# Gate projections as seven block products, with the weight-block sums made in a DRAM scratch

**Profile.** How to read it: one execution, slowest core, us unless ns; L and a number is a source line. 1 busy time by engine, 2 the same in 40 slices (tenths; PEclk the granted TensorE clock), 3 DMA queues, 4 the chain that set the end, 5 groups by cost and what they waited for, 6 DMA issues and landing times.

```text
span 835.4 us, 10178 instructions
## 1 busy us (share of the span) xinstructions
PE 819.5 (98%) x4111; PEld 696.8 (83%) x4111; DVE 503.1 (60%) x556; ACT 348.7 (42%) x393; POOL 20.8 (2%) x30
## 2 busy tenths in 40 slices
PE   7999999999999999999999999999999999999994
PEld 7989988899888888888888889888888888888883
DVE  3647645567364424414428685885669566957698
ACT  4549343494335223232225025653545345435430
POOL 1100100000001000000000010000000000000000
PEclk9999999999999999999999999999999999999998
DMA  9541313313113323323723407017301810270002
GB/s 311 194 151 52 101 51 101 101 50 100 51 58 97 111 89 100 100 100 100 301 100 93 159 4 250 1 51 252 101 0 51 302 51 0 81 272 1 0 1 100
DMA packets 68215, 87.52 MB, mean 105 GB/s; under 512 B 1581, under 2 KB 51798, under 8 KB 68182
## 3 DMA queue, kind: packets, MB, share of 16 engines
q1 hardware_dynamic: 68182, 87.06, 31.0%
HBM read 84.96 MB, written 2.10 MB: 104 GB/s over the span
## 4 chain that ended last, share of the span: by engine, by line
PE 94%; DVE 4%; issue 1%; DMA 1%; DVEq 0%; SPq 0%; ACT 0%
PE bank L1267 30%; PE bank L1268 30%; PE bank L1269 30%; DVE two L1167 1%; PE bank L1437 1%; DVE two L1179 1%; DMA two<-in_mem_dram 1%; PE bank L1479 0%; PE bank L1431 0%; PE bank L1402 0%; PE bank L1547 0%; PE bank L1294 0%; DVE two L1184 0%; DVE w_lo L760 0%; DVE decay L1173 0%
## 5 line engine op out<-in xcount | busy, mean ns | idle before, releaser
L1267 PE MATMUL bank<-x_hi,w_hi 128*128 128x512 f32 (+1 forms) x704 | 268.5, 381 | 0.0
L1269 PE MATMUL bank<-x_hi,w_lo 128*128 128x512 f32 (+1 forms) x704 | 267.2, 380 | 0.0
L1268 PE MATMUL bank<-x_lo,w_hi 128*128 128x512 f32 (+1 forms) x704 | 267.2, 380 | 0.0
L755 DVE TENSOR_TENSOR w_lo<-raw,w_hi 128x2048 fp32r<-128x2048 f32 x40 | 91.4, 2290 | 107.7 <-ACT w_hi L473 107.4
L1269 PEld LDWEIGHTS bank<-x_hi,w_lo 128*128 128x128 f32 x704 | 132.4, 188 | 25.1
L1267 PEld LDWEIGHTS bank<-x_hi,w_hi 128*128 128x128 f32 x704 | 132.4, 188 | 24.7
L1268 PEld LDWEIGHTS bank<-x_lo,w_hi 128*128 128x128 f32 x704 | 132.5, 188 | 24.4
L1267 PE MATMUL bank<-w_hi,y_hi 128*128 128x512 f32 (+1 forms) x320 | 121.5, 380 | 0.4 <-DVE two L1167 0.4
L1269 PE MATMUL bank<-w_hi,y_lo 128*128 128x512 f32 (+1 forms) x320 | 121.1, 379 | 0.0
L1268 PE MATMUL bank<-w_lo,y_hi 128*128 128x512 f32 (+1 forms) x320 | 121.1, 378 | 0.0
L473 ACT ACTIVATE w_hi<-raw 128x2048 fp32r<-128x2048 f32 x40 | 76.4, 1915 | 41.5 <-PE bank L1269 36.8
(11 more groups left out here) (180 smaller groups left out, 834.6 us busy)
## 6 DMA issues: line engine op xcount, KB each, us to landing
raw<-in_w_in_dram SPq DMA_DIRECT2D x28, 1024.0 KB, 5.0
raw<-in_w_up_dram SPq DMA_DIRECT2D x16, 1024.0 KB, 8.8
small<-in_w_down_dram SPq DMA_DIRECT2D x12, 1024.0 KB, 7.0
raw<-in_w_branch_dram SPq DMA_DIRECT2D x6, 1024.0 KB, 5.0
raw<-in_w_o_dram SPq DMA_DIRECT2D x4, 1024.0 KB, 5.1
raw<-in_w_down_dram SPq DMA_DIRECT2D x4, 1024.0 KB, 4.7
two<-in_x_dram SPq DMA_DIRECT2D x2, 1024.0 KB, 11.4
small<-in_w_mem_v_dram SPq DMA_DIRECT2D x2, 1024.0 KB, 12.0
```

Of the source, the lines that this page charges most:

```text
L755: dve.tensor_tensor(w_lo[:, slot, :], raw[:, r, :], w_hi[:, slot, :].bitcast(F32), ALU.subtract)\
L1267: pe.matmul(dst, a[0], b[0], start=first, stop=False, skip_group_check=goes_on)
L1268: pe.matmul(dst, a[0], b[1], start=False, stop=False, skip_group_check=goes_on)
L1269: return pe.matmul(dst, a[1], b[0], start=False, stop=last, skip_group_check=goes_on)
```

**Starting point.**

- median of 3 runs: 836.59 us (835.17 to 837.24)
- the profiled execution: 837.19 us, its span 835.4 us
- TensorE busy: 819.5 us, 98% of the span
- VectorE, ScalarE, GpSimd busy: 60%, 42%, 2%
- granted TensorE clock: 0.993
- chain that ended last: 94% TensorE, 4% VectorE
- DMA: 87.52 MB, mean 105 GB/s; 31% of the 16 engines' time

**Reference program.**

```python
proj = jnp.einsum('bsd,dc->bsc', x, w_in)
cb, cc, ch, hq, hf, hi, hg, mq, ga, gb, gc = jnp.split(proj, split_idx, axis=-1)
...
merged = (jax.nn.sigmoid(ga + b_ga) * jnp.einsum('bsw,wd->bsd', y_a, w_branch[0])
          + jax.nn.sigmoid(gb + b_gb) * jnp.einsum('bsw,wd->bsd', y_b, w_branch[1])
          + jax.nn.sigmoid(gc + b_gc) * jnp.einsum('bsw,wd->bsd', y_c, w_branch[2]))
mixed = jnp.einsum('bsd,de->bse', merged, w_o)
x = _layer_norm(ALPHA * x + mixed, ln1_g, ln1_b)

h = jnp.square(jax.nn.relu(jnp.einsum('bsd,df->bsf', x, w_up)))
x = _layer_norm(ALPHA * x + jnp.einsum('bsf,fd->bsd', h, w_down), ln2_g, ln2_b)
```

**Modification.** Each gate (1024 by 1024 weights) becomes seven products of blocks of 512 inputs, 512 features and 256 tokens (`m1` to `m7`), between the two branch slabs `b0` and `b1`. Four of the seven take a sum of weight blocks. ScalarE copies three of the results out of PSUM (two of them negated), VectorE adds three others to them, and four sums of blocks of x are made once. The weight sums, for the three gates and for the MLP's four groups, are no longer made by VectorE: GpSimd issues transfers that copy blocks into a scratch in DRAM and others that add blocks to it, and the slabs are loaded from there. A gate now has nine slabs. The MLP's loads go in order through five buffers. The loops over gates are unrolled.

```diff
-S_GATE, N_GATE = S_PROJ + 2 * N_PROJ, 6
+S_GATE, N_GATE = S_PROJ + 2 * N_PROJ, 9
...
+SUMS = ("m5", "m7", "m6", "m4")
+BLOCK_OF = dict(m1=(1, 1), m3=(2, 2), m2=(2, 1))
+RING = 5
+
+
+FIRST_GATE = ("m1", "m2", "b0", "b1", "m6", "m7", "m4", "m5", "m3")
+LATER_GATE = ("m1", "m2", "m6", "m7", "m4", "b0", "m5", "m3", "b1")
+X_BANK, Y_BANK, Z_BANK, BRANCH_BANK = 6, 4, 0, 2
+GATE_BANK = dict(m1=X_BANK, m6=X_BANK, m7=X_BANK, m4=X_BANK, m5=Y_BANK, m3=Y_BANK, m2=Z_BANK)
...
+        def four(buf):
+            return buf.rearrange("p (k t) -> p k t", k=4)
...
+        x11, x21 = (slice(0, 4), slice(0, 256)), (slice(0, 4), slice(256, 512))
+        x12, x22 = (slice(4, 8), slice(0, 256)), (slice(4, 8), slice(256, 512))
+        m5_sum, m7_sum = four(two[:, 0, :]), four(small[:, 4096:5120])
...
+        def sum_of(q, name):
+
+            return block_sums[q, SUMS.index(name)]
+
+        def block_of(q, k, n):
+            if q >= 3:
+                return down_block(q - 3, k, n)
+            at = COL["gate"] + q * D + (n - 1) * WID
+            return win[:, 4 * (k - 1):4 * k, at:at + WID]
+
+        def gate_acc(name, t):
+            return bank[GATE_BANK[name] + t // 2][:, (t % 2) * 256:(t % 2 + 1) * 256]
+
+        def gate_bank(name, u):
+            return bank[GATE_BANK[name] + u]
 
         def as_block(buf):
             return buf.rearrange("p (k c) -> p k c", k=PAIRS)
...
-            with sp.Fori(0, 3) as i:
-                for h in range(2):
-                    for j in range(2):
-                        load(i * N_GATE + (S_GATE + 3 * h + j), (3 * h + j) % 2,
-                             win[:, :, ds(i * D + (COL["gate"] + h * WID + j * 256), 256)], KD)
-                    load(i * N_GATE + (S_GATE + 3 * h + 2), (3 * h + 2) % 2,
-                         wbr[:, ds(i * HEADS, HEADS), h * WID:(h + 1) * WID], HEADS)
-
-            sp.wait_ge(branch_split, 8)
+            def gate_load(i, name):
+                s = gate_slab(i, name)
+                if name[0] == "b":
+                    h = int(name[1])
+                    load(s, s % 2, wbr[:, i * HEADS:(i + 1) * HEADS, h * WID:(h + 1) * WID], HEADS)
+                elif name in SUMS:
+                    sp.wait_ge(sums_made, 96 * (i + 1))
+                    load(s, s % 2, as_block(sum_of(i, name)), PAIRS)
+                else:
+                    load(s, s % 2, block_of(i, *BLOCK_OF[name]), PAIRS)
+
...
+            sp.wait_ge(merge_done, 2 * KD + 4)
+            sp.wait_ge(gate_done, gate_made(2, "m5", 1))
             sp.dma_start(resid, x_t).then_inc(x_again, 16)
+            out_load(3)
             for n, v in enumerate((ln1_g, ln1_b, ln2_g, ln2_b)):
                 sp.dma_start(ln_par[:, n, :], v.to_broadcast((P, D))).then_inc(ln_landed, 16)
...
+            def ring_load(s, to, src):
...
-                    sp.wait_ge(slab_lo, down_slab(g - 1, "m7") + 1)
-                sp.dma_start(as_block(raw_b), down_block(g, 2, 2)).then_inc(b_landed, 16)
-                if g == 0:
+                elif n == 4:
                     sp.wait_ge(x1_ready, 2 * TB)
                 else:
-                    sp.wait_ge(sums_made, 4 * g)
-                sp.dma_start(as_block(raw_c), down_block(g, 1, 2)).then_inc(c_landed, 16)
-                up_load(g, 2)
-                up_load(g, 3)
-                direct(g, 4, down_block(g, 2, 1), PAIRS)
+                    sp.wait_ge(slab_lo, s - RING + 1)
+                sp.dma_start(to, src).then_inc(ring_landed[n % RING], 16)
...
+            def sums_begin(g):
+
+                for name, k, n in (("m5", 1, 1), ("m7", 2, 2), ("m6", 1, 1), ("m4", 2, 1)):
+                    for part in (slice(0, 2), slice(2, 4)):
+                        pool.dma_start(as_block(sum_of(g, name))[:, part], block_of(g, k, n)[:, part])\
+                            .then_inc(sum_begun[name], 16)
+
+            def sums_add(g):
+
+                for name in ("m5", "m7"):
+                    pool.wait_ge(sum_begun[name], 32 * (g + 1))
+                    for part in (slice(0, 2), slice(2, 4)):
+                        pool.dma_start(as_block(sum_of(g, name))[:, part], block_of(g, 1, 2)[:, part],
+                                       accum_op=ALU.add).then_inc(sums_made, 16)
+                pool.wait_ge(sums_made, 96 * g + 64)
+                pool.wait_ge(sum_begun["m6"], 32 * (g + 1))
+                pool.dma_start(sum_of(g, "m6"), sum_of(g, "m7"), accum_op=ALU.add,
+                               max_dma_last_dim=8192).then_inc(sums_made, 16)
+                pool.wait_ge(sums_made, 96 * g + 80)
+                pool.wait_ge(sum_begun["m4"], 32 * (g + 1))
+                pool.dma_start(sum_of(g, "m4"), sum_of(g, "m6"), accum_op=ALU.add,
+                               max_dma_last_dim=8192).then_inc(sums_made, 16)
...
-
-            pool.wait_ge(branch_split, 8)
-            pool.memset(merged, 0.0).then_inc(merge_done, 1)
+                sums_begin(half)
+            for q in range(6):
+                sums_add(q)
+                if q < 4:
+                    sums_begin(q + 2)
 
...
+            def gate_hi(s):
+
+                n = s - S_GATE
+                if n < 4:
+                    act.wait_ge(tile_done, OUT_ROUND * MAIN - 2 * (3 - n))
+                else:
+                    act.wait_ge(gate_done, 4 * (n - 3))
+                act.wait_ge(slab_landed[s % 2], s * 8 - (16 + 8 * (s % 2)))
+                act.activation(w_hi[:, s % 4, :], raw[:, s % 2, :], ACT.Copy).then_inc(slab_hi, 1)
+
+            def ahead(i, name):
+                gate_hi(gate_slab(i, name) + 3)
+
+            def gate_copies(i, name):
+
+                to = dict(m1="z11", m6="z12", m7="z22")[name]
+                for u in range(2):
+                    act.wait_ge(gate_done, gate_made(i, name, u))
+                    if i and name != "m7":
...
+                    act.activation(gate_pair(to, u), gate_bank(name, u), ACT.Identity, scale=1.0 if name == "m1" else -1.0)\
+                        .then_inc(gate_copied, 1)
+
+            def gate_opens(i, name):
+
+                for t in range(4):
+                    if name == "z21":
+                        act.wait_ge(gate_done, gate_made(i, "m4", t // 2))
+                    else:
+                        act.wait_ge(gate_summed, summed(i, name, t // 2))
+                    src = gate_acc("m4", t) if name == "z21" else gate_half(name, t)
+                    n = i * KD + (0 if name[2] == "1" else 4) + t
+                    act.activation(gate_half(name, t), src, ACT.Sigmoid, bias=par[:, n:n + 1]).then_inc(gate_opened, 1)
...
+            def branch_copy(h, c):
+                act.wait_ge(gate_done, gate_made(0, "b%d" % h, c))
+                act.activation(merged[:, 4 * h + c, :], bank[BRANCH_BANK + c % 2], ACT.Copy).then_inc(branch_kept, 1)
...
+            for i in range(1, 3):
+                if i == 1:
+                    gate_opens(0, "z12")
+                ahead(i, "m1")
+                gate_copies(i, "m1")
+                ahead(i, "m2")
+                gate_copies(i, "m6")
+                ahead(i, "m6")
+                gate_copies(i, "m7")
+                ahead(i, "m7")
+                gate_opens(i, "z11")
+                ahead(i, "m4")
+                gate_opens(i, "z21")
+                ahead(i, "b0")
+                ahead(i, "m5")
+                gate_opens(i, "z22")
+                ahead(i, "m3")
+                gate_opens(i, "z12")
+                ahead(i, "b1")
+                if i == 2:
...
+            def gate_sums(i, z):
+
+                name, came = dict(z11=("m2", "m1"), z22=("m5", "m7"), z12=("m3", "m6"))[z]
+                for u in range(2):
+                    dve.wait_ge(gate_copied, copied(i, came, u))
+                    dve.wait_ge(gate_done, gate_made(i, name, u))
+                    dve.tensor_tensor(gate_pair(z, u), gate_pair(z, u), gate_bank(name, u), ALU.add)\
+                        .then_inc(gate_summed, 1)
+
+            def gate_merge(i, f):
+                for c in range(4):
+                    k = 4 * f + c
+                    row = merged[:, k, :].rearrange("p (a t) -> p a t", a=2)
+                    g = gate_tile(f, c)
+                    dve.wait_ge(gate_opened, opened(i, "z12" if f else "z21", c))
+                    if i == 0:
+                        dve.wait_ge(branch_kept, k + 1)
+                        dve.tensor_tensor(row, row, g, ALU.mult).then_inc(merge_done, 1)
+                    else:
+                        dve.wait_ge(gate_done, gate_made(i, "b%d" % f, c))
+                        src = bank[BRANCH_BANK + c % 2].rearrange("p (a t) -> p a t", a=2)
+                        dve.tensor_tensor(g, g, src, ALU.mult).then_inc(branch_read, 1)
+                        dve.wait_ge(merge_done, KD * (i - 1) + k + 1)
+                        dve.wait_ge(branch_read, KD * (i - 1) + k + 1)
+                        dve.tensor_tensor(row, row, g, ALU.add).then_inc(merge_done, 1)
 
             def merged_parts(h):
```

(267 more changed lines are left out.)

89 lines of the change are left out of this document (50 added, 39 removed).

**Effect.** New time over old: 1.041, so slower.

The changed kernel is slower: 871.55 us (median of 6 runs, 869.38 to 873.01) against 836.91 us (6 runs, 835.17 to 838.61). The ratio is 1.041, 95% interval 1.0397 to 1.0424. The profiled execution has a span of 870.9 us against 835.4 us before, 35.5 us more.

What follows compares the result with a forecast made beforehand. The prediction took TensorE, busy throughout at full clock, to bound the gates. From 836.6 us it took 9.6 us for narrower matmuls and added 6 us of waits: 833.0 us, range 826 to 847.

Steps and rivals of the forecast that it cites:

- the term for added waits: Gates: TensorE waits at the branch slabs, which now have two PSUM banks, add together about 6 us.
- The pair at the second branch slab: `b1`, tile 2's bank: waits of about 1.2 us in the second gate, some 3.8 us in the last.
- The pair at the first branch slab: `b0` of the two later gates: the same chain without the split costs TensorE about 0.6 us each.
- every slab as already landed: Gates: a raw buffer's 11.5 us fits load (5.0 us) and both splits (4.2 us), with background scratch transfers perhaps barely.
- The gain: Gates on TensorE: 576 matmuls of 512 columns (130.6 us) become 1008 of 256 columns (121.0 us), saving 9.6 us.
- The risk that was named: Gates: transfers sharing DMA engines make loads 9 us, losing some 15 us, ending at 848 us; slower outcome given 0.30.
- VectorE's sums in the MLP were off the path: MLP: VectorE's weight sums did not hold up the kernel, so dropping them gives nothing.

**Why the prediction was wrong.**

The forecast was 833.0 us, range 826 to 847; the kernel took 871.55 us.

- **The main cause.** The changed kernel's queues on ScalarE and VectorE put the preparation of a slab ahead of the copy, sum or merge that frees a PSUM bank. With nothing but that order mended, all transfers kept, the kernel took 837.13 us: the order costs 34.4 us. It does so in two parts: TensorE idles 34.7 us in six places (5.1 us with the order mended), and behind the long ones it runs at half clock, with the starts of 512-column matmuls 0.43 us apart instead of 0.23 us.
- **The step that failed** is the term for added waits, put at 6 us in all and measured at 34.7 us. The prediction named the waits that having only two PSUM banks brings at the two branch slabs of the later gates. The pair at the second branch slab it priced by its chain (high part, low part, in the last gate a split of four tiles, merge) at 1.2 and 3.8 us, and they took 1.76 and 4.18 us. The pair at the first branch slab it priced by the same chain at 0.6 us each, and they took 6.17 and 7.07 us. Two waits of the first gate it put at nothing: 5.46 us for the copy of the first branch tile, and 10.0 us before `m3`, where the sum that frees the bank stood behind a slab and four merges. These four make 28.7 of the 34.7 us, and all four have a load in their chain.
- **Why it failed.** The prediction took every slab as already landed, since a raw buffer has 11.5 us for a load of 5.0 us and splits of 4.2 us. But a load begins only when the low part of an earlier slab has freed the buffer, and the high part of that slab waits in its turn behind a copy of a finished product. The chain before the wait of 6.17 us is copy 0.5, high 1.9, low 2.3, load, high 1.9, low 2.2, merge 0.7 us: 9.5 us, and the load. With a load of 5 us (transfers left out) it took 14.6 us, with one of 7.64 us 17.3 us, where TensorE had 11.2 us of its own work.
- **A term that was missing** is the clock. Summed over the gates, the starts of the matmuls lie 11.1 us further apart than the waits and their undisturbed distance (0.2267 and 0.120 us) explain, against 1.3 us in the kernel that has neither transfers nor the bad order: about 9.8 us. The prediction counted no half-clock matmuls behind a wait.
- **The gain was right.** It was put at 9.6 us, from 256-column matmuls that start 0.120 us apart (not half of 0.2267 us). Without transfers and with the order mended, the kernel took 828.03 against 836.98 us, 8.95 us less. The account of the changed kernel closes: -9.6 + 34.7 + 9.8 = 34.9 us, with 35.5 us between the spans.
- **The risk that was named** for the slower side, transfers that share the DMA engines with the loads, is real and was over-sized: put at 15 us with loads of 9 us, it measured 8.4 us in the changed kernel and 9.1 us with the order mended, with loads of about 7 us. It did not decide the outcome: with the transfers left out and the order kept, the kernel still took 863.19 us. Between 262 and 480 us GpSimd's software queue took 46.0% and the hardware queue 41.8% of the engines' time:

```profile
q0 software_dynamic: 6803, 21.67, 46.0%
q1 hardware_dynamic: 10532, 31.74, 41.8%
```

  The Trainium skill, page "DMA: Bandwidth & Descriptors", section "SWDGE vs HWDGE vs iDMA", says that an engine takes turns between the queues that the software path and the hardware path feed. The near-equal shares fit that; single turns were not looked at.
- **That VectorE's sums in the MLP were off the path** held: from the first transposes of the layer norm to the end, 365.0 us before and 364.6 us after.

**What to carry to other kernels.**

In these kernels ScalarE and VectorE took their instructions in the order in which the kernel lists them, and moving a few of them was worth 34.4 us. So an instruction that frees a bank for the busiest engine must not stand behind one that waits for something needed only later. When you cost such a place, follow the wait back through every buffer that has to come free, the load's own start included: whether each buffer keeps up on average says nothing of the length of one chain. And add to each idle stretch of TensorE the half-clock stretch that can follow it. It is not a fixed share: here it was about 10 us with 34.7 us of idle time, and about 11 us with 24.6 us when the transfers were left out.

**What the runs showed of the hardware that was not expected.**

- Short idle stretches had unequal sequels. After a wait of 1.77 us at the second gate's last branch slab, in the kernel without transfers, five matmuls ran at the higher clock and then eight, from 394.3 us on, at half clock, 0.43 us apart; after one of 1.76 us at the same place, in the changed kernel, none did. With the transfers kept and the order mended, eight did so behind a wait of 2.52 us. So the price of a short wait can't be read from its length alone.
- Moving 58.7 MB through the software queue over the whole kernel, half of it adding to blocks in DRAM, lengthened the median 1 MB load in the gates only from 5.0 to about 7 us, although the engines' share between 262 and 480 us went from 0.37 to 0.88.
- At the higher clock half the columns took 0.120 of 0.2267 us, 53% of the time; by my estimate from these two, about 0.013 us of each matmul does not shrink with the columns. At the lower clock no such part shows: 0.213 and 0.427 us.
